# 34 matmuls into an unread bank around the last two key turns of an encoder block

### What does this kernel compute?

```python
shift, scale, gate = jnp.split(silu(c) @ w_ada + b_ada, 3, axis=-1)
h = rms_norm(x, norm_g) * (1.0 + scale) + shift
qa, ka, va, fa, za, qb, kb, vb, zb, ga, gb = jnp.split(h @ w_in, offsets, axis=-1)
qa, ka = rms_norm(qa by head, fox_q_g), rms_norm(ka by head, fox_k_g)
log_f = log_sigmoid(fa + b_forget)
F = cumsum(log_f)
# for each block of 128 queries and each head
logits = q @ k.T * scale + F[queries] - F[keys]        # causal
ya = softmax(logits) @ v
# ...
x = x + gate * ((sigmoid(ga) * yA + sigmoid(gb) * yB) @ w_out)
```

### What was edited?

A helper issues matmuls of 128x128 by 512 columns on data that is long in place, into a PSUM bank that nobody reads any more at that point. It is called three times: nine matmuls before the turn of the last block but one, twenty after the first scores and before the last turn, and five after it. A wait for the last values' copies, which free the bank, stands in front.

```diff
+        def keep_busy(times):
+
+            for _ in range(times):
+                nc.tensor.matmul(ps_v[1][0][:], hH[:, 0, 0, :], hH[:, 0, 0:4, :], start=True, stop=True)
+
...
         mm.then_inc(mm_k, 1)
+        pe.wait_ge(v_done, NB)
+        keep_busy(9)
         turn(seat(NB - 2))
         before_last_turn()
+        keep_busy(20)
         turn(seat(NB - 1))
+        keep_busy(5)
```

### What did one profiled run look like?

One profiled execution on the slowest core, in us unless ns is written; L12 is line 12 of the kernel. 1 busy time (PEld: TensorE's weight loads), 2 busy tenths in 40 slices (PEclk: granted clock), 3 DMA queues, 4 the chain that ended last, 5 costly groups with the idle time before them and its releaser, 6 DMA issues.

```text
span 540.2 us, 10049 instructions; the slowest of 8 cores (537.4 to 540.2 us)
## 1 busy us (share of the span) xinstructions
PE 480.6 (89%) x3418; PEld 441.6 (82%) x3418; DVE 339.0 (63%) x517; ACT 285.8 (53%) x543; POOL 36.3 (7%) x28
## 2 busy tenths in 40 slices
PE   0279998999999999997599989979999999989996
PEld 0268977899999999985499989869899887989996
DVE  3477686556545344345566685677757867878782
ACT  1192334564646355555567674746767454784330
POOL 0000000000000000031001611011120000000000
PEclk9999999999999999999589998989999889999999
DMA  8999421226242222112347531320179654442701
GB/s 221 323 325 325 153 78 40 79 79 195 79 157 80 77 79 79 41 34 89 72 92 142 121 69 67 104 56 20 61 235 278 214 194 130 149 153 79 272 21 59
DMA packets 24893, 69.17 MB, mean 128 GB/s; under 512 B 2090, under 2 KB 12778, under 8 KB 21626
## 3 DMA queue, kind: packets, MB, share of 16 engines
q1 hardware_dynamic: 24844, 68.53, 41.5%
HBM read 63.17 MB, written 1.18 MB: 119 GB/s over the span
## 4 chain that ended last, share of the span: by engine, by line
PE 63%; DVE 14%; ACT 9%; issue 8%; DMA 3%; SPq 1%; DVEq 1%; ACTq 0%
PE bank L319 13%; PE bank L310 4%; PE bank L311 3%; PE bank L312 3%; PE bank L955 3%; PE bank L973 3%; DMA w_ada<-in_w_ada 3%; PE bank L359 2%; PE bank L939 2%; PE bank L961 2%; PE bank L1442 2%; PE bank L940 2%; PE bank L1443 2%; PE bank L1444 2%; DVE w_sum L637 2%
## 5 line engine op out<-in xcount | busy, mean ns | idle before, releaser
L310 PE MATMUL bank<-WK_hi,x_hi 128*128 128x512 f32 x128 | 52.8, 413 | 5.9 <-DVE WV_lo L629 5.9
L319 PEld LDWEIGHTS bank<-WV_hi,x_hi 128*128 128x128 f32 x256 | 47.2, 189 | 10.2
L319 PE MATMUL bank<-WV_hi,x_hi 128*128 128x264 f32 (+1 forms) x256 | 51.8, 284 | 0.0
L319 PE MATMUL bank<-WV_lo,x_hi 128*128 128x264 f32 (+1 forms) x256 | 51.7, 283 | 0.0
L319 PE MATMUL bank<-WV_hi,x_lo 128*128 128x264 f32 (+1 forms) x256 | 51.7, 283 | 0.0
L312 PE MATMUL bank<-WK_hi,x_lo 128*128 128x512 f32 x128 | 50.7, 396 | 0.0
L311 PE MATMUL bank<-WK_lo,x_hi 128*128 128x512 f32 x128 | 50.7, 396 | 0.0
L1190 DVE TENSOR_TENSOR Plo<-bank,Phi 128x512 fp32r<-128x512 f32 x48 | 31.8, 686 | 14.3 <-ACT Phi L1073 13.0
L1073 ACT ACTIVATE Phi<-bank 128x512 fp32r<-128x512 f32 x48 | 27.3, 598 | 24.6 <-PE bank L973 24.6
L955 PE MATMUL bank<-Phi,Vs 128*128 128x128 f32 x192 | 36.5, 280 | 3.7 <-DVE Y L1195 3.7
L319 PEld LDWEIGHTS bank<-WV_hi,x_lo 128*128 128x128 f32 x256 | 39.5, 189 | 0.0
(11 more groups left out here) (299 smaller groups left out, 1333.4 us busy)
## 6 DMA issues: line engine op xcount, KB each, us to landing
raw<-in_w_units SPq DMA_DIRECT2D x16, 1024.0 KB, 7.2
w_ada<-in_w_ada SPq DMA_DIRECT2D x16, 512.0 KB, 12.0
x_row<-in_x_rows SPq DMA_DIRECT2D x16, 512.0 KB, 3.4
x_raw<-in_x_blocks SPq DMA_DIRECT2D x14, 512.0 KB, 4.3
unit_raw<-in_w_units SPq DMA_DIRECT2D x7, 1024.0 KB, 8.5
w_raw<-in_w_in SPq DMA_DIRECT2D x8, 512.0 KB, 19.6
w_gate<-in_w_ada SPq DMA_DIRECT2D x8, 512.0 KB, 4.3
Ka<-K SPq DMA_DIRECT2D x7, 512.0 KB
```

The source lines that it names most:

```text
L310: nc.tensor.matmul(out, hi, WKh[:, k, :], start=k == 0, stop=False)
L319: mm = nc.tensor.matmul(out, x, w[:, k, cols], start=first and k == 0, stop=last and k == KT - 1)
```

### How long did it take before?

| what | before |
|---|---|
| time, median of 3 runs | 541.47 us (540.48 to 541.73) |
| profiled execution, its own time | 541.8 us |
| span of its slowest core (core 1) | 540.2 us |
| spans of the 8 cores | 537.4 to 540.2 us |
| mean granted TensorE clock by core | 0.963 to 0.971 |
| TensorE busy with matmuls | 480.6 us, 89% of the span |
| VectorE busy | 339.0 us, 63% |
| ScalarE busy | 285.8 us, 53% |
| chain that ended last | PE 63%, DVE 14%, ACT 9%, issue 8%, DMA 3% |

### What did the forecast say?

It took a VectorE and ScalarE chain norming the last keys as the bound around the last two key turns, TensorE waiting. Gains 0.87, 1.4 and 2.1 (4.4) off 541.5 gave 537.1, with a small loss 537.3 us, between 534.8 and 540.6.

### Faster or slower?

New time over old: 0.9926, so faster.

The time fell from 541.12 us (median of 4 runs, 540.48 to 541.73) to 537.41 us (median of 4, 535.97 to 538.25). The ratio is 0.9926, with a 95% interval of 0.9905 to 0.9948: 2.8 to 5.1 us of gain.

What follows compares the result with a forecast made beforehand.

Steps and rivals of the forecast that it cites:

- the fillers fit into the waits: Before the last two key turns: nine take 2.1 us of a 2.53 us wait; twenty take 4.6, ending near 260, before 260.71.
- the clock would then hold: Around the last two key turns: TensorE stays at 2.4 GHz, a 512-column score matmul taking 0.23 us instead of 0.43.
- 0.87 us on the last turn: Last key turn: falls from 1.94 to about 1.07 us, a gain of 0.87 us.
- 1.4 us on the four scores behind it: Four scores behind the last turn: bound by four row maxima at 0.70 us each instead of matmuls, gaining about 1.4 us.
- 2.1 us on the stretch from the unit: From the end of the unit's low half to 275.79: 5.35 us, nearly all half-speed matmuls; gain counted as 2.1 us.
- Its sum of 4.4 us: Total gain predicted around the last two turns: last turn 0.87, four scores about 1.4, stretch from the unit 2.1 us.
- a small loss: Allowance on the forecast time, moving it from 537.1 to 537.3 us.
- the 541.5 us that it started from: Time of the kernel before from which the forecast subtracted its 4.4 us gain.
- the heads behind pass nearly all of it on: Heads after the two turns: run as a pipeline and should pass nearly all of the 4.4 us to the end.
- Its way to the other side: Before the last turn: clock falls despite fillers, twenty take 8.6 us, turn 3.9 late, time near 545.4; slower had chance 0.07.
- Its milder case: Between 265 and 270 us: remaining waits of one to two microseconds lower the clock again, leaving about 2.5 us of gain.

### Why was the prediction right, and where its sum was off?

The forecast was 537.3 us and the measured time 537.41. The main cause is the one it named: in the kernel before, TensorE's granted clock falls to 1.2 GHz in the idle waits around the last two key turns and stays there for about 20 us (254.4 to 274.9 us on the slowest core); matmuls in these waits keep it at 2.4 GHz. From the first of the two turns to the first score of the next head it took 22.03 to 22.19 us before on six of the 8 cores and 18.45 to 18.48 us after on all 8: 3.6 us, beside a measured gain of 3.7 (4.0 by the ratio).

- It said that the fillers fit into the waits. Right: nine took 2.23 us and twenty 4.70, and 0.51 and 0.78 us of wait were left ahead of the two turns.
- It said that the clock would then hold. Right over these waits on 15 of 16 cores in two traces of the changed kernel; with only the nine left in, the clock fell on all 8 cores inside the long wait, the last turn took 1.94 us again, and the gain was gone (ratio 0.9995).
- It put 0.87 us on the last turn. Right: 1.94 to 1.07.
- It put 1.4 us on the four scores behind it, which would be bound by four row maxima of VectorE at 0.70 each. Mis-sized: from the last turn to the first matmul of the unit 1.76 us came back (9.86 to 8.10), 0.89 beside the turn's 0.87. A new wait took the rest: the third score stood 0.90 us until ScalarE's exponential of an earlier score had freed its bank, which half speed had hidden, and VectorE idled 0.65 us with it.
- It put 2.1 us on the stretch from the unit (the weights projected during head 0) to the next head's first score. Somewhat too much: 4.34 to 4.78 us became 2.8, so 1.5 to 2.0.
- Its sum of 4.4 us was thus too high by 0.8: it should have been 3.6. That the forecast still came within 0.1 us is in part luck: "a small loss" took off 0.2 without a source, and the 541.5 us that it started from became 541.12 with a fourth run.
- It said that the heads behind pass nearly all of it on. Right on average: twenty more fillers ahead of the last turn, at full clock, delayed it by 3.5 to 5.0 us, 3.8 on the mean of the 8 cores, and the span, averaged over cores and executions, rose by 3.7 us. It left out that the clock also falls in later stretches, near 326, near 360 and between 416 and 448 us, and not on the same cores each time: from the first score of head 1 to its end a core took 262.0 to 264.9 us before and 257.2 to 262.3 after.
- Its way to the other side, fillers at half speed that hold the last turn back, is real, but came on one core of 16: where a late DMA made the first scores wait 1.55 us, the clock fell behind that wait, the twenty took 5.81 us, and the last turn was 2.35 us late. That core was the slowest of its execution. With the nine left out, the twenty ran at half speed for a part on four cores of 8 and held the last turn back by 1.4 to 2.8 us.
- Its milder case, that the waits of one to two microseconds left between 265 and 270 us lower the clock again, came on none of the 16 cores. A wait of that size can do it: with the five behind the last turn taken out, four of 8 cores lost the clock in or just behind a wait of about 1.2 us, were 2.4 to 3.2 us late at the first score of the next head, and the time was 541.10 us (ratio 0.998).

The groups are thus not alike. The twenty carry the gain, with the five behind them; the time without the nine (ratio 0.9938) cannot be told from the whole change, though five of its cores lost the clock for a while and its span, averaged over cores and executions, was 1.2 us longer. The later half-speed stretch near 326 us, on all 8 cores of the trace before, was missing on seven and on five of 8 in two traces of the changed kernel. On the core that was followed, it made the difference of 1.6 us between the gain at 312 us and the gain near 326. On average most of the gain is made around the two turns: with both kernels side by side, the mean span fell by 3.9 us, and this stretch became shorter by 3.4 us on the mean of the 8 cores. What made the later stretches come and go was not tried.

The Trainium skill, "TensorE: Matmul & The Clock Gate", section "What's actually happening", describes the throttled clock as the default state, which activity releases; the trace agrees: behind the empty waits the clock was 0.50, with fillers in them 1.00. The start of the kernel before fits too: after a wait of 4.39 us its first 512-column matmuls, near 30 us, follow each other every 0.43 us and those near 33 us every 0.23, though the row of the granted clock shows 1.00 for both. The same section says that the monitor runs on by itself and is not reset when a kernel starts; the run without the nine fits that, since the wait was 2.50 to 2.55 us on all 8 cores and the clock fell at its end on three, a little later on two and not at all on three, but no run here shows the cause of that difference.

### What carries over to other kernels?

Where a row of the granted clock falls behind a wait of TensorE that no other work can fill, matmuls into a free bank are worth trying; count their gain from what TensorE alone ends in the slow stretch, and look for the wait (here a bank that another engine frees) that full speed will uncover. Try each wait of such a group by itself, also the short one behind it, since the time is that of the slowest core and a wait can lower the clock on some cores only: here five fillers in a wait of 1.2 us kept most of the gain, and nine in a wait of 2.5 us changed the time by nothing that could be told apart. Keep the fillers shorter than the wait: too many delay the end by about their whole excess (here 3.7 us for 3.8, averaged over the cores). And where the clock also falls elsewhere, compare spans over all cores and several executions, since one trace can gain more or less by stretches far from the change.

### What was not expected of the hardware?

- Behind a wait of about 1.2 us after a turn of eight matmuls the clock fell on four cores of 8 for about 10 us (on one of them only in the next wait, of 0.90 us), while waits of 0.90 and 1.51 us a few microseconds later, in the changed kernel, lowered it on none of the 16 traced cores.
- The clock can be back soon after a fall: on one core, without the nine, it was at half speed in 256 to 258 us and its mean was already 0.72 in 258 to 260, with TensorE busy without a wait. In the kernel before it stayed low until about 275 us on six cores, through a wait of 3.9 to 4.8 us; on the other two it came back near 257 and 256 us and fell again in that wait. That busy matmuls are what brings it back was not tried by itself.
- The small transfer that the first scores need landed at different times on the cores, from no wait for it to 1.55 us of wait in the same execution.
